# x transposed raw and in column pieces, its inverse root applied where the products are evicted

### Which function is being tuned?

```python
def first_block(x, norm_g, w_in, ...):
    h = rms_norm(x, norm_g[layer])          # x * rsqrt(mean(x*x, axis=-1) + eps) * g
    proj = jnp.einsum('bsd,de->bse', h, w_in[layer])
    qa, ka, va, ga, qb, kb, vb, gb = jnp.split(proj, splits, axis=-1)
    ...
    mixed = concat([ya * silu(ga), yb * silu(gb)])
    x = x + mixed @ w_out
def second_block(x, c, w_ada, b_ada, ...):
    mod = silu(c) @ w_ada + b_ada           # six rows of modulation
    ...
```

### What was edited?

x comes in five pieces of columns, with the first four weight chunks between them. Two parameters (the norm's gain and c) come first, on ScalarE's queue; the others are issued by GpSimd and transposed after the first panel. x is transposed as it is; the squares are summed during the first panel (first halves of the columns in slots 0 and 1, second halves in slot 5), and the inverse root scales the rows when products are evicted (`scaled_out`, `row_scale`, also in the gates of the first block). The first panel's four modulation pieces are added in slots 1, 3, 5 and 6. Short runs of spare transposes (`keep_busy`) stand ahead of and between the first groups.

```diff
-    0, 16, 32, 48, 64, 80, 96, 102, 106, 107)
+    0, 32, 48, 64, 80, 16, 96, 102, 106, 107)
...
+        X_PIECES = ((0, 256), (256, 512), (512, 1024), (1024, 1536), (1536, D))
...
-            for s in range(ST):
-                sp.dma_start(X[:, s, :], x[0, s * P:(s + 1) * P, :]).then_inc(x_landed, 16)
-            for j in range(2):
-                load_chunk(W_IN, j, 4 * N_A * HD, first=True)
-            for t, r, src, n in [(0, C_NORM, norm_g, KT), (0, C_PREMIX, g_pre_mix_2, KT),
-                                 (0, C_POSTMIX, g_post_mix_2, KT), (0, C_PREFFN, g_pre_ffn_2, KT),
-                                 (0, C_POSTFFN, g_post_ffn_2, KT), (0, C_C, c_2, KT), (0, C_QLAT, g_q_lat_2, QT),
-                                 (0, C_KVLAT, g_kv_lat_2, VT), (0, C_QN, q_norm_g, 1), (0, C_KN, k_norm_g, 1),
-                                 (1, 0, b_ada_2, 6 * KT), (2, 0, conv_b_2, 2 * FT)]:
-                sp.dma_start(PARAM[r:r + n, t, :], src.rearrange("a (r n) -> (a r) n", n=P)).then_inc(par_landed, 16)
-            sp.dma_start(PARAM[0:2 * FT, 3:6, :], conv_w_2[0].rearrange("t (r n) -> r t n", n=P)).then_inc(par_landed, 16)
             C_B0 = 4 * N_A * HD
-            for j in range(2, RING):
-                load_chunk(W_IN, j, C_B0, first=True)
-            sp.dma_start(sink[:], bass.AP(sinks_2.tensor, 0, [[0, P], [1, SWA_H]])).then_inc(misc_landed, 16)
-            sp.dma_start(hot, bucket_hot).then_inc(misc_landed, 16)
-            sp.wait_ge(const_ready, 1)
-            sp.dma_start(table[0:BUCKETS, :], rel_bias_2).then_inc(misc_landed, 16)
+            for j, (a, b) in enumerate(X_PIECES):
+                sp.dma_start(X[:, :, a:b], x[0, :, a:b].rearrange("(s p) n -> p s n", p=P)).then_inc(x_landed[j], 16)
+                if j < RING:
+                    load_chunk(W_IN, j, C_B0, first=True)
...
-            panels(6, W_IN, C_B0, upto(W_IN, 0), g1_ada(0), free_ada_done=4)
+
+            def first_ada(slot):
+                if slot in (0, 1, 3, 4):
+                    load_ada(0, 1024 * (slot - slot // 3))
+
+            panel(W_IN, C_B0, upto(W_IN, C_B0 + PANEL), first_ada)
+            panels(5, W_IN, C_B0 + PANEL, upto(W_IN, 0), g1_ada(1), free_ada_done=4)
...
+            nc.gpsimd.memset(ident[:], 0.0).then_inc(pool_step, 1)
+            nc.gpsimd.memset(zero_c[:], 0.0).then_inc(pool_step, 1)
+            pool.wait_ge(pool_step, 2)
+            select(ident[:], ALU.not_equal, 0, 1, -1, 1.0).then_inc(const_ready, 1)
...
+            for t, r, src, n in [(0, C_PREMIX, g_pre_mix_2, KT),
+                                 (0, C_POSTMIX, g_post_mix_2, KT), (0, C_PREFFN, g_pre_ffn_2, KT),
+                                 (0, C_POSTFFN, g_post_ffn_2, KT), (0, C_QLAT, g_q_lat_2, QT),
+                                 (0, C_KVLAT, g_kv_lat_2, VT), (0, C_QN, q_norm_g, 1), (0, C_KN, k_norm_g, 1),
+                                 (1, 0, b_ada_2, 6 * KT), (2, 0, conv_b_2, 2 * FT)]:
+                nc.gpsimd.dma_start(PARAM[r:r + n, t, :], src.rearrange("a (r n) -> (a r) n", n=P)).then_inc(par_landed, 16)
+            nc.gpsimd.dma_start(PARAM[0:2 * FT, 3:6, :], conv_w_2[0].rearrange("t (r n) -> r t n", n=P)).then_inc(par_landed, 16)
+            nc.gpsimd.dma_start(sink[:], bass.AP(sinks_2.tensor, 0, [[0, P], [1, SWA_H]])).then_inc(misc_landed, 16)
+            nc.gpsimd.dma_start(hot, bucket_hot).then_inc(misc_landed, 16)
+            nc.gpsimd.dma_start(table[0:BUCKETS, :], rel_bias_2).then_inc(misc_landed, 16)
...
+            for at, src in ((C_NORM, norm_g), (C_C, c_2)):
+                act.dma_start(PARAM[at:at + KT, 0, :], src.rearrange("a (r n) -> (a r) n", n=P)).then_inc(norm_landed, 16)
...
+            def x_square(s, half):
+
+                for j in range(3 + 2 * half):
+                    act.wait_ge(x_landed[j], 16)
+                nc.scalar.activation(X_SQ, X[:, s, 1024 * half:1024 * (half + 1)], ACT.Square,
+                                     accum_out=squares[:, 2 * s + half:2 * s + half + 1]).then_inc(act_step, 1)
+                act.wait_ge(act_step, T.ready(act_step))
+
+            act.wait_ge(const_ready, 1)
             act.wait_ge(par_ready, 1)
             nc.scalar.activation(silu_c[:], col[:, C_C:C_C + KT], ACT.Exp, scale=-1.0).then_inc(silu_ready, 1)
-            for _ in range(AHEAD):
+            columns_hi(0, aT_hi, *norm)
+            split()
+            columns_hi(1, aT_hi, *norm)
+            split()
+            split()
+            columns_hi(2, aT_hi, *norm)
+            columns_hi(3, aT_hi, *norm)
+            for slot in range(SLOTS):
+                if slot >= 2:
+                    for j in COLUMNS[slot]:
+                        columns_hi(j, aT_hi, *norm)
                 split()
-            act.wait_ge(const_ready, 1)
-            first_panel(aT_hi, lambda k: col[:, C_NORM + k:C_NORM + k + 1], lambda k: zero_c[:])
+                if slot < 2:
+                    x_square(slot, 0)
+                if slot == 5:
+                    for s in range(ST):
+                        x_square(s, 1)
+                    act.nop().then_inc(var_ready, 1)
+                    root(0)
...
+            def scaled_out(dst):
+
+                for s in range(ST):
+                    products(s)
+                    nc.vector.tensor_scalar(dst(s), PS[:, s, :], stat[:, 8 + s:9 + s], None, ALU.mult)\
+                        .then_inc(acc_free[s], 1)
...
+            dve.wait_ge(norm_T, 1)
+            nc.vector.tensor_copy(col[:, 0:2 * KT], PS[:, 6, 0:2 * KT]).then_inc(par_ready, 1)
...
+            norm = lambda k: col[:, C_NORM + k:C_NORM + k + 1]
+            columns_lo(0, aT_lo, aT_hi, norm)
+            split()
+            columns_lo(1, aT_lo, aT_hi, norm)
+            split()
+            split()
+            columns_lo(2, aT_lo, aT_hi, norm)
+            columns_lo(3, aT_lo, aT_hi, norm)
             dve.wait_ge(silu_ready, 1)
             link(nc.vector.tensor_scalar(silu_c[:], silu_c[:], 1.0, None, ALU.add))
             link(nc.vector.reciprocal(silu_c[:], silu_c[:]))
             link(nc.vector.tensor_tensor(silu_c[:], silu_c[:], col[:, C_C:C_C + KT], ALU.mult))
-            dve.wait_ge(acc_zeroed, 2)
-
-            def g1(slot, kt):
-                if slot % 2 == 0:
-                    ada(ADA_1, slot // 2, kt)
-
-            def g1_slot(slot, kt):
+            dve.wait_ge(acc_zeroed, 1)
+            for slot in range(SLOTS):
+                if slot >= 2:
+                    for j in COLUMNS[slot]:
+                        columns_lo(j, aT_lo, aT_hi, norm)
+                if slot == SLOTS - 1:
+                    scaled_out(lambda s: QKV_B[:, s, 0:PANEL])
                 split()
-                g1(slot, kt)
-
-            def ada_piece(acc, p, slot, kt0):
-
-                if slot % 2 == 0:
-                    ada(acc, slot // 2 % 2, p * 2 + (kt0 + slot // 4))
-
-            def qkv_b(p):
-                for slot in range(SLOTS):
-                    if slot == SLOTS - 1:
-                        copy_out(lambda s: QKV_B[:, s, ds(p * PANEL, PANEL)])
-                    g1_slot(slot, p)
-
-            first_panel(lambda slot: g1(slot, 0), aT_lo, aT_hi, lambda k: col[:, C_NORM + k:C_NORM + k + 1])
-            copy_out(lambda s: QKV_B[:, s, 0:PANEL])
+                if slot == 5:
+                    mean(0, [D], 2)
+                if slot in (1, 3, 5, 6):
+                    ada(ADA_1, (1, 3, 5, 6).index(slot), 0)
+                if slot == 5:
+                    inverse_rms(0)
...
+            def x_group(j):
+                if j in (0, 1, 2, 4, 6):
+                    pe.wait_ge(x_landed[(0, 1, 2, 4, 6).index(j)], 16)
+                transpose_group(j, lambda s, k: X[:, s, P * k:P * (k + 1)])
+
             pe.wait_ge(const_ready, 1)
-            pe.wait_ge(par_landed, 16 * 13)
+            keep_busy(6, B_O)
+            pe.wait_ge(norm_landed, 32)
+            pe.transpose(PS[:, 6, 0:2 * KT], PARAM[0:2 * KT, 0, :], ident[0:2 * KT, 0:2 * KT]).then_inc(norm_T, 1)
+            base = T.ready(aT_ready, 8) - 8
+            x_group(0)
+            keep_busy(4, B_O)
+            x_group(1)
+            keep_busy(8, B_O)
+            for slot in range(SLOTS):
+                pe.wait_ge(aT_ready, base + slot + 1)
+                chunk(slot, KT)
+                for j in ((2, 3), (4,), (5,), (6,), (7,), (), (), ())[slot]:
+                    x_group(j)
+            pe.wait_ge(const_ready, 2)
+            pe.wait_ge(par_landed, 16 * 11)
             for t, r in enumerate(PARAM_ROWS):
                 tr = pe.transpose(PS[:, 6 + t // 4, P * (t % 4):P * (t % 4) + r], PARAM[0:r, t, :], ident[0:r, 0:r])
```

More of the change, by code:

```diff
@@ L160, in block_kernel @@
         KR = rows(19456, ROPE)
+        X_SQ = arena[:, 6144:6144 + 1024]
         MIX = rows(4096, D)
@@ L232, in block_kernel @@
         ada_done = sem("ada_done")
-        x_landed, par_landed, misc_landed = sem("x_landed"), sem("par_landed"), sem("misc_landed")
+        x_landed = [sem(f"x_landed{j}") for j in range(5)]
```

(78 more changed lines are left out.)

### What does the profiler show before the change?

How to read it: one execution, slowest core, us unless ns; L and a number is a source line. 1 busy time by engine, 2 the same in 40 slices (tenths; PEclk the granted TensorE clock), 3 DMA queues, 4 the chain that set the end, 5 groups by cost and what they waited for, 6 DMA issues and landing times.

```text
span 1947.8 us, 30404 instructions
## 1 busy us (share of the span) xinstructions
PE 1906.2 (98%) x9784; PEld 1609.2 (83%) x9784; DVE 1359.8 (70%) x1834; ACT 1049.6 (54%) x1687; POOL 112.1 (6%) x199
## 2 busy tenths in 40 slices
PE   6999999999999999999999999999999999999998
PEld 5888888888887788888888778888888888888886
DVE  5677776677777745568877767777777776655555
ACT  5544545554445464457664444656666666544444
POOL 1000000001000013331100000000000000000000
PEclk9999999999999999999999998999999999999999
DMA  7788777578788864466678874677777766555554
GB/s 255 269 292 283 247 256 247 189 250 298 271 281 309 286 182 130 120 191 208 208 243 288 292 257 161 225 234 241 235 231 243 231 211 192 174 187 194 193 191 140
DMA packets 233656, 444.80 MB, mean 228 GB/s; under 512 B 14189, under 2 KB 105930, under 8 KB 232186
## 3 DMA queue, kind: packets, MB, share of 16 engines
q1 hardware_dynamic: 230890, 430.20, 66.7%
q0 software_dynamic: 2704, 13.82, 2.3%
HBM read 439.72 MB, written 4.24 MB: 228 GB/s over the span
## 4 chain that ended last, share of the span: by engine, by line
PE 90%; DVE 3%; DMA 3%; ACT 2%; issue 1%; SPq 0%; POOL 0%; DVEq 0%; ACTq 0%; POOLq 0%
PE PS L1678 56%; PE PS L1995 17%; PE PS L1996 8%; PE PS L1772 1%; PE PS L1714 1%; PE PS L1783 1%; DMA ada_raw<-in_w_ada 1%; ACT w_hi L625 1%; PE PS L1758 1%; DVE w_lo L1036 1%; PE PS L1793 1%; PE PS L1794 1%; DMA raw<-in_w_in 1%; DMA arena<-in_x 1%; PE PS L1791 1%
## 5 line engine op out<-in xcount | busy, mean ns | idle before, releaser
L1036 DVE TENSOR_TENSOR w_lo<-raw,w_hi 128x1024 fp32r<-128x1024 f32 x618 | 755.0, 1224 | 452.5 <-ACT w_hi L625 444.9
L1678 PE MATMUL PS<-w_hi,aT 128*128 128x512 f32 (+1 forms) x3264 | 1044.1, 394 | 6.3 <-DVE arena L1512 2.3
L625 ACT ACTIVATE w_hi<-raw 128x1024 fp32r<-128x1024 f32 x618 | 652.9, 1059 | 619.7 <-PE PS L1678 413.4
L1678 PEld LDWEIGHTS PS<-w_hi,aT 128*128 128x128 f32 x3264 | 611.6, 188 | 139.2 <-issue 4.8
L1678 PE MATMUL PS<-w_lo,aT 128*128 128x512 f32 (+1 forms) x1632 | 633.0, 388 | 0.0
L1995 PE MATMUL PS<-aT,w_hi 128*128 128x512 f32 x1408 | 490.8, 395 | 2.1 <-DVE aT L1165 2.1
L1996 PE MATMUL PS<-aT,w_lo 128*128 128x256 f32 x1408 | 390.9, 278 | 0.0
L1678 PEld LDWEIGHTS PS<-w_lo,aT 128*128 128x128 f32 x1632 | 306.9, 188 | 59.3 <-issue 0.2
L1995 PEld LDWEIGHTS PS<-aT,w_hi 128*128 128x128 f32 x1408 | 264.8, 188 | 64.1 <-DVE aT L1165 2.3
L1996 PEld LDWEIGHTS PS<-aT,w_lo 128*128 128x128 f32 x1408 | 264.8, 188 | 0.2 <-issue 0.2
L1086 DVE SCALAR_TENSOR_TENSOR arena<-ada_raw,silu_c,arena 128x1024 f32<-128x1024 f32 x192 | 246.4, 1283 | 15.9 <-DMA ada_raw<-in_w_ada 15.5
(11 more groups left out here) (218 smaller groups left out, 1291.4 us busy)
## 6 DMA issues: line engine op xcount, KB each, us to landing
raw<-in_w_in SPq DMA_DIRECT2D x256, 512.0 KB, 4.1
ada_raw<-in_w_ada SPq DMA_DIRECT2D x192, 512.0 KB, 4.9
raw<-in_w_up SPq DMA_DIRECT2D x176, 512.0 KB, 3.5
raw<-in_w_down SPq DMA_DIRECT2D x88, 512.0 KB, 4.1
raw<-in_w_out SPq DMA_DIRECT2D x32, 512.0 KB, 5.5
raw<-in_w_o SPq DMA_DIRECT2D x32, 512.0 KB, 5.7
raw<-in_w_uq SPq DMA_DIRECT2D x18, 512.0 KB, 5.2
raw<-in_w_ukv SPq DMA_DIRECT2D x16, 512.0 KB, 4.3
```

The lines of the kernel that those rows point to most:

```text
L625: nc.scalar.activation(w_hi[:, m % RING, :], raw[:, m % RING, :], ACT.Copy).then_inc(hi_ready, 1)
L1036: nc.vector.tensor_tensor(w_lo[:, m % RING, :], raw[:, m % RING, :], w_hi[:, m % RING, :].bitcast(F32), ALU.subtract).then_inc(lo_ready, 1)
L1678: mm = pe.matmul(dst, l, r, start=first and j == 0, stop=last and j == 2)
```

### What were the times without the change?

| what | value |
|---|---|
| median of 3 runs | 1957.0 us (1949.25 to 1958.76) |
| the profiled execution's own time, its span | 1949.63 us, 1947.8 us |
| TensorE, VectorE, ScalarE busy | 98%, 70%, 54% |
| granted TensorE clock | 0.996 |
| ScalarE's first square of x (all of x has landed) | starts at 8.18 us |
| one group of transposes between chunks | 0.89 us |
| DMA share, 0 to 13.5 us / 13.5 to 22 us / 22 to 48.5 us | 0.88 / 0.43 / 0.76 |
| DMA share, 48.5 to 150 us / 150 to 250 us / 250 to 350 us | 0.83 / 0.79 / 0.73 |
| TensorE busy in 48.5 to 150 us / 150 to 250 us / 250 to 350 us | 101.50 of 101.50 / 100.00 of 100.00 / 99.29 of 100.00 us |

### What did the forecast say?

TensorE, busy 98% of the span, was taken to set the time. First chunk 12.6 us earlier, less 1.8 and 1.2 us of transposes, leaves 9.6; with 0 to 3 us allowed for delays, likeliest 9 less, 1948 us, range 1941 to 1955.

### What happened to the run time?

New time over old: 0.9948, so faster.

The changed kernel took 1939.88 us in the median of 20 runs (1935.9 to 1950.38), the kernel before 1950.55 us in the median of 20 (1946.88 to 1962.06). The ratio is 0.9948, 95% interval 0.9935 to 0.9962: 10.1 us less (1950.55 x 0.0052). The three runs shown ahead of the prediction had a median of 1957.0 us, 6.5 us above the median of the twenty. The measured 0.52% lies close to the bound of 0.5% that the forecast's chances turn on, and the interval reaches to both sides of it.

The account below looks back on a forecast made before the run.

Parts of the forecast that it names:

- the bound of 0.5%: Whole kernel: 0.5% is 9.8 us; chances faster by more 0.45, within 0.5% 0.46, slower 0.09.
- TensorE sets the time, and what is won in the opening lasts to the end: Whole span: TensorE is busy 98%, so a microsecond won before the stream of chunks should last to the end.
- The base: Time of the kernel before, from which the forecast took 9 us to reach 1948 us.
- First chunk near 9.5 us: Opening: TensorE starts the first chunk near 9.5 us instead of 22.08, 12.6 us earlier.
- Two groups of transposes, 1.8 us: Opening: two groups that ran ahead of the first chunk come back on the path, costing 1.8 us.
- The parameter transposes: Opening: transposes of the parameters come back on the path, costing 1.2 us.
- No large stall in the first panel: First panel: ScalarE and VectorE have about 20 us of work in 29 us, so no large stall.
- 0 to 3 us for a late piece or a slow clock: Opening: allowance of 0 to 3 us lost to a late piece or a slow TensorE clock after a wait.
- Sum: Opening: 12.6 us earlier, with 1.8 and 1.2 us back on the path, leaves 9.6 us; likeliest 9 us less.
- Scaling at the eviction costs nothing visible: Evictions of products: scaling there replaces copies of the same size, at no visible cost.
- The way to slower: GpSimd's fourteen parameter transfers land singly, 4.0 us each, 8 to 64 us; TensorE waits, about 1973 us; slower's chance 0.09.

### Why the gain was forecast nearly right and the time was missed

The main cause of the measured 10.1 us (ratio 0.9948, 0.9935 to 0.9962): TensorE starts the first chunk at 10.03 us instead of 22.08, because both paths to it were cut, the wait for thirteen parameter transfers and the wait of the transposes for x's inverse root; 10.5 us of it are left at the start of the second panel of 512 columns (38.06 for 48.56 us). With the parameters moved alone the second panel came at 47.59 us and the kernel took 1950.49 us, with no difference that shows (ratio 1.0006, 0.9979 to 1.0032); with x raw and in pieces alone, eleven parameters still ahead, it came at 43.63 us and the ratio was 0.9969 (0.9947 to 0.9992). Alone 1.0 and 4.9 us, together 10.5.

Point by point:

- TensorE sets the time, and what is won in the opening lasts to the end: borne out within the scatter. 10.5 us at the second panel stand against 10.1 us of time, with an interval of 7.4 to 12.7 us. The two profiled executions were still 10.5 us apart in the first block's attention (308.0 for 318.5 us) and 8.1 at their ends (spans 1947.8 and 1939.7).
- The base was the step that failed. The forecast took 9 us from 1957.0, the median of three runs that lay 9.5 us apart, and gave 1948 us with a range from 1941; 20 runs of the kernel before have a median of 1950.55 us, and the same 9 us from there is 1941.55. The measured 1939.88 us lies below the range. The profiled execution, from which every duration came, had taken 1949.63 us, which should have set the base or at least widened the range downwards.
- First chunk near 9.5 us, with a piece of x and the norm's column in hand at 5: 10.03. TensorE stood until 5.32 us for c, one of the two parameters sent first, the transposes of x began at 5.56, and the norm's column was copied by 5.85.
- Two groups of transposes, 1.8 us, come back on the path: mis-sized. A group transposes 256 columns of x. Raw it takes 0.44 us (x4 records) where the product with the diagonal took 0.89 (x8). Six groups now stand behind the first chunk and take 0.87 + 4 x 0.44 = 2.6 us, while four took 3.6 before; instead of 1.8 us added, 0.9 went. The parameter transposes came to 0.5 us instead of 1.2.
- No large stall in the first panel, and 0 to 3 us for a late piece or a slow clock: there was a stall of 1.81 us. The forecast had reasoned from the amount of VectorE's work and not from its order. A split and a modulation piece stood ahead of the eviction on VectorE. With the fourth modulation piece moved behind the eviction, TensorE no longer waited there and the second panel started at 35.81 us; by an estimate from both traces about 1.2 us of the stall are this piece, the rest a weight chunk that landed late.
- Sum: 12.05 + 0.9 - 0.5 - 1.8 is about 10.6, measured 10.5. That the gain was nearly right is in part luck: the first chunk came 0.5 us later than forecast, the transposes of x gave 2.7 us and those of the parameters 0.7 us more, and the stall took 1.8 us where 0.6 had been set aside (9.6 less 9).
- Scaling at the eviction costs nothing visible: both halves take 1.40 us on VectorE, the copies before took 1.28.
- The way to slower, fourteen parameter transfers of GpSimd one after the other: they overlapped (issued 0.5 us apart, 5.0 to 6.7 us each to land), and TensorE did not wait for them.
- Pieces or raw: with x landing whole but transposed raw the second panel came at 40.08 us. So the parameters alone bring 1.0 us, everything but the pieces 7.5 more, the pieces 2.0. Of the 7.5 the shorter transposes are a part: with x's transposes made as a product with the identity the second panel came 1.8 us later than in the changed kernel.
- The spare transposes were not left out in any run, so what they bring is not shown.

### What carries over to other kernels?

The longest wait in a profile is worth only the distance to the next path that leads to the same place: here removing the 13.6 us wait for parameters brought 1.0 us alone. Before forecasting a time, place the profiled execution and the few timed runs against each other; here a base from three runs that scatter by 0.5% was off by 6.5 us, two thirds of the gain. When a stage is pulled forward, look at the order of work on the engine that frees its buffers.

### What was not expected of the hardware?

The raw transposes need half of what the product with a matrix needs: with the same x and the identity as a product a group took 0.89 us (x8 records), as a transpose 0.44 (x4). The Trainium skill, "TensorE: Matmul & The Clock Gate", section Terms, calls the transpose mode four times faster for FP32; here it was twice.

The first transposes of the opening ran at half the later pace (0.85 to 0.9 us from one group of four to the next piece of work, 0.44 behind the first chunk), while the granted clock in the profile's windows stood at 1.00, the level of 2.4 GHz. Then the first chunk's passes followed each other 0.31 and 0.23 us apart, as in the chunks behind it, though TensorE had done nothing but transposes until then. With x landing whole, TensorE stood 1.5 us for it, did the same transposes from 8.75 us on, and began the first chunk slowly all the same (3.61 us for its twelve passes, 2.77 for the next); with the parameters ahead of x it was 3.44 and 2.75. So transposes alone had brought the full pace in the changed kernel and not yet in the other two; why is not shown. The Trainium skill, "TensorE: Matmul & The Clock Gate", section Part 4: PE-mode transpose, says that the full clock does not engage for transposes; the changed kernel's first chunk speaks against that, the slow start of the other two does not.

On a queue of its own a small transfer passed long ones: a parameter of 8 KB, issued on GpSimd's queue at 8.19 us, landed 5.2 us later, at 13.4, while a weight chunk issued on SyncE's queue at 5.00 us landed at 15.1 (10.1 us) and the last piece of x, issued there at 6.37, at 16.7 (10.3 us). The Trainium skill, "DMA: Bandwidth & Descriptors", section Queues, rings and completion order, has each DMA engine take turns between the queues that have work; the trace agrees.
